# First block: the expert norm's mean products between the output projections, and the first queries tile by tile

## The edit

On TensorE, the mean product of tile j - 1 is issued after output projection j, and that of tile 7 after all. On ScalarE, the square of tile j - 1 stands behind the cuts made for output projection j. Of the first queries, those of the first 128 tokens go over the tiles of `xm` outside and over the four outputs inside; for that the four banks are waited for, and the weights of all four taken, ahead of the first product.

```diff
-            def mean_square(n):
-
-                for k in range(KD):
+            def mean_square(n, ks=range(KD)):
+
+                for k in ks:
                     pe.wait_ge(sem["sq_ready"], n * KD + k + 1)
                     mm = pe.matmul(NORM[:, 0:S], T["ones_d"][:, :], sq[:, k, :], start=(k == 0),
                                    stop=(k == KD - 1))
-                mm.then_inc(sem["norm_full"], 1)
+                    if k == KD - 1:
+                        mm.then_inc(sem["norm_full"], 1)
...
             for j in range(KD):
                 project_halved(G_OUT + j, lambda k: T["m_high"][:, k, :], lambda k: T["m_low"][:, k, :],
                                x_ready(2) if j == 0 else None)
-
-            mean_square(U_NORM)
+                if j >= 1:
+                    mean_square(U_NORM, [j - 1])
+
+            mean_square(U_NORM, [KD - 1])
...
                     for j in range(4):
-                        g = G_PEER + 5 * t + j
-                        bank_free_1(pe, g_free, g)
+                        bank_free_1(pe, g_free, G_PEER + 5 * t + j)
                         if t == 0:
                             taken.append((w.at, w.take(KD)))
+                    turns = [(j, k) for j in range(4) for k in range(KD)]
+                    if t == 0:
+                        turns = [(j, k) for k in range(KD) for j in range(4)]
+                    for j, k in turns:
+                        g = G_PEER + 5 * t + j
                         before, tiles = taken[j]
-                        for k in range(KD):
-                            if j == 0:
-                                pe.wait_ge(sem["xm_ready"], (1 + t) * KD + k + 1)
-                            mm = pe.matmul(G[:, bank(g), 0:P], tiles[k], xm[:, k, cols], start=(k == 0),
-                                           stop=(k == KD - 1))
-                            if k == 0 and t == TT - 1:
-                                w.free(mm, before)
-                        mm.then_inc(g_full, 1)
+                        pe.wait_ge(sem["xm_ready"], (1 + t) * KD + k + 1)
+                        mm = pe.matmul(G[:, bank(g), 0:P], tiles[k], xm[:, k, cols], start=(k == 0),
+                                       stop=(k == KD - 1))
+                        if k == 0 and t == TT - 1:
+                            w.free(mm, before)
+                        if k == KD - 1:
+                            mm.then_inc(g_full, 1)
...
             for j in range(KD):
                 halves_of.ahead(act, G_OUT + j)
-            def updated(k):
-                if k == KD - 1:
-                    act.activation(T["warm"][:, :], T["eps"][:, :], ACT.Sqrt)
-                evacuated_1(act, g_free, G_OUT + k)
-
-            squares(updated)
+                if j >= 1:
+                    evacuated_1(act, g_free, G_OUT + j - 1)
+                    square(j - 1)
+            act.activation(T["warm"][:, :], T["eps"][:, :], ACT.Sqrt)
+            evacuated_1(act, g_free, G_OUT + KD - 1)
+            square(KD - 1)
             root(F_NORM)
```

More of the change, by code:

```diff
@@ L881, in copy_out, with squares, square @@
                 act.activation(out, G[:, bank(g), 0:width], func, **kw).then_inc(g_free[bank(g)], 1)
-            def squares(ready=None):
+            def squares():
                 for k in range(KD):
-                    if ready:
-                        ready(k)
-                    act.activation(sq[:, k, :], x[:, k, :], ACT.Square).then_inc(sem["sq_ready"], 1)
+                    square(k)
+            def square(k):
+                act.activation(sq[:, k, :], x[:, k, :], ACT.Square).then_inc(sem["sq_ready"], 1)
             def next_x(t):
```

## The program it belongs to

```python
def rms_norm(x, w):
    xf = x.astype(jnp.float32)
    y = xf * lax.rsqrt(jnp.mean(xf * xf, axis=-1, keepdims=True) + EPS)
    return (y * w.astype(jnp.float32)).astype(x.dtype)

def peer_ffn(xm, w_query, sub_keys, expert_u, expert_v):
    ...
        q = (xblk @ w_query).reshape(B, TOKEN_BLOCK, N_PEER_HEADS, 2, SUBKEY_DIM)
        s = jnp.einsum('bthpd,hpnd->bthpn', q, sub_keys).astype(jnp.float32)
        vals, idx = lax.top_k(s, PEER_TOPK)
        ...
        u = expert_u[eidx]
    ...

def first_block(...):
    ...
    for l in range(DEPTH):           # DEPTH = 2, 256 tokens, D_MODEL = 1024
        ...
        x = x + g1[:, None, :] * (merged @ w_out[l])
        xf = modulate(rms_norm(x, norm_ffn_w[l]), sh2, sc2)
        x = x + g2[:, None, :] * peer_ffn(xf, w_query[l], sub_keys[l], expert_u[l], expert_v[l])
```

## Where the time went without the edit

| | |
|---|---|
| time, median of 3 | 3498.69 us (3497.84 to 3501.43) |
| span of the profiled execution | 3498.0 us |
| TensorE matmuls busy | 3191.9 us (91%) |
| VectorE busy | 2460.8 us (70%) |
| ScalarE busy | 1664.9 us (48%) |
| GpSimd busy | 1141.5 us (33%) |
| mean granted TensorE clock | 0.979 of full speed |
| chain that ended last, TensorE's share | 40% |

### Its profile

The page is one execution under the profiler, slowest core; times in us unless marked ns, Lnnn a source line. Parts: engine busy times, 40 slices in busy tenths (PEclk is TensorE's granted clock), DMA queues, the critical chain, the costliest instruction groups (busy, mean ns, idle before and its releaser), DMA issues. The chain is left out here.

```text
span 3498.0 us, 48333 instructions
## 1 busy us (share of the span) xinstructions
PE 3191.9 (91%) x16922; PEld 2423.0 (69%) x16922; DVE 2460.8 (70%) x4772; ACT 1664.9 (48%) x3730; POOL 1141.5 (33%) x1243
## 2 busy tenths in 40 slices
PE   6997989998789988899877999999999999999999
PEld 5895444443278944444432788999988888999988
DVE  6776666776667566666675777867687777867686
ACT  3633333333356433333333555666555555766553
POOL 1315667777613076677775000002000000002000
PEclk7999999999999999999999999999999999999999
DMA  7679999999966699999999454444466564444565
GB/s 298 207 273 369 409 409 409 409 409 409 409 231 204 204 386 409 409 409 409 409 409 375 141 186 145 145 134 139 155 186 188 179 184 144 139 139 139 157 187 162
DMA packets 258286, 936.98 MB, mean 268 GB/s; under 512 B 29312, under 2 KB 30720, under 8 KB 257792
## 3 DMA queue, kind: packets, MB, share of 16 engines
q0 software_dynamic: 161280, 587.27, 42.7%
q1 hardware_dynamic: 96768, 346.62, 30.9%
HBM read 932.73 MB, written 1.05 MB: 267 GB/s over the span
## 5 line engine op out<-in xcount | busy, mean ns | idle before, releaser
L824 PE MATMUL M<-rows,diag 128*128 128x512 f32 x2048 | 970.6, 609 | 192.4 <-DMA rows<-in_expert_v_dram,expert 162.7
L1346 DVE CUSTOM_DVE_ANT_0 rows<-rows,G 128x1024 f32<-128x1024 f32 x512 | 616.6, 1219 | 426.0 <-DMA rows<-in_expert_u_dram,expert 341.1
L824 PEld LDWEIGHTS M<-rows,diag 128*128 128x128 f32 x2048 | 364.9, 190 | 746.5 <-DMA rows<-in_expert_v_dram,expert 414.0
L334 DVE TENSOR_TENSOR w_low<-ring,w_high 128x1024 fp32r<-128x1024 f32 x560 | 689.3, 1234 | 267.0 <-ACT w_high L326 247.9
L326 ACT ACTIVATE w_high<-ring 128x1024 fp32r<-128x1024 f32 x560 | 591.0, 1058 | 257.5 <-PE G L417 133.5
L544 POOL DMA_INDIRECT rows<-in_expert_u_dram,expert x512 | 483.9, 945 | 340.3 <-DVE expert L1329 140.1
L544 POOL DMA_INDIRECT rows<-in_expert_v_dram,expert x512 | 484.1, 946 | 183.3 <-issue 120.6
L353 PE MATMUL G<-x_halves,w_high 128*128 128x256 f32 x1360 | 400.0, 294 | 4.3 <-DVE w_low L334 3.9
L356 PE MATMUL G<-x_halves,w_low 128*128 128x256 f32 x1360 | 385.4, 283 | 0.0
L1054 ACT ACTIVATE diag<-const,weight 128x128 f32<-128x128 f32 x512 | 198.2, 394 | 268.9 <-PE M L824 267.8
L355 PE MATMUL G<-x_halves,w_high 128*128 128x256 f32 x1104 | 314.0, 284 | 0.0
(11 more groups left out here) (408 smaller groups left out, 6135.8 us busy)
## 6 DMA issues: line engine op xcount, KB each, us to landing
ring<-in_stream_dram SPq DMA_DIRECT2D x632, 512.0 KB, 3.5
ada_ring<-in_ada_stream_dram POOLq DMA_DIRECT2D x80, 512.0 KB, 4.9
rows<-in_ada_stream_dram POOLq DMA_DIRECT2D x16, 512.0 KB, 16.3
rows<-in_expert_u_dram,expert POOLq DMA_INDIRECT x512, 15.9
rows<-in_expert_v_dram,expert POOLq DMA_INDIRECT x512, 15.9
ada_ring<-in_stream_dram SPq DMA_DIRECT2D x8, 512.0 KB, 5.6
spare<-in_stream_dram SPq DMA_DIRECT2D x6, 512.0 KB, 7.5
sq<-in_stream_dram SPq DMA_DIRECT2D x4, 512.0 KB, 9.5
```

Of the source, the lines that this page charges most:

```text
L334: dve.tensor_tensor(T["w_low"][:, part, :], T["ring"][:, place.slot(chunk, slots), :], T["w_high"][:, part, :].bitcast(F32), ALU.subtract) ...
L824: mm = pe.matmul(M[:, 2 * t + half, :], T["diag"][:, n % 4, :], T["v_rows"][:, n % SLOTS, half * 512:(half + 1) * 512], start=(h == 0 and ...
L1346: dve.tensor_tensor_reduce(row, row, TOKENS, 1.0, 0.0, ALU.mult, ALU.add, T["hid"][:, r, k:k + 1]).then_inc(sem["u_used"], 1)
```

## On the chip

About level: a run takes 0.20% more time than it did.

The kernel takes 3506.54 us (median of 18, 3504.47 to 3511.09), the one before, run beside it, 3499.82 us (3497.77 to 3505.05). The ratio is 1.0020, with a 95% interval of 1.0013 to 1.0027: 7 us slower, between 4.5 and 9.4.

What follows compares the result with a forecast made beforehand. TensorE was taken to bound the output projections. Per layer, norm 0.8 us later plus 2 us of waits, less 1.0 gained by queries, loses 1.8; two layers lose 3.6: 3498.7 + 3.6, say 3502.5 us, range 3496.5 to 3507.

Steps and rivals of the forecast that it cites:

- The products moved ahead: Output projections on TensorE: six of eight mean products, 0.45 us each, move ahead of the last projection's end, delaying it 2.7 us.
- The wait: Five output projections with a cut: the mean product waits 0.4 us for the square behind ScalarE's cut, 2 us together.
- The end of the norm: Behind the last projection: last add and square, 1.14 us, and last product, about 0.6, stand where 3.61 us stood.
- The first queries: First queries, per layer: tile-by-tile order takes back about 1.4 us, copies of four outputs cost 0.4 more: 1.0 us gained.
- the forecast's 2.1 us: First queries' halves, 9.43 and 7.31 us: 2.1 between, about 1.4 recoverable by order, the rest second layer's clock of 0.50.
- The rival: TensorE's idle moments bring clock 0.50 into projections and both layers' queries, 2 us more each; 3507 us with longer waits; chance 0.13.

Runs made afterwards that it cites:

- The norm's part alone: The change with the first queries put back output by output, so only mean products and squares moved against the kernel before: 3507.03 us against 3498.98, ratio 1.0024.
- the second set of the whole change: The whole change measured once more with no edit, against the kernel before: 3507.24 us against 3498.98, ratio 1.0021.

## Looking back

### Why the prediction was right in its mechanism and short in its size

The forecast was 3502.5 us, 3.6 us slower, within a range up to 3507, and most of its chance lay on a difference within 0.2%; measured were 3506.54 us, 6.7 us slower, a ratio of 1.0020, right on that bound. That the time lies inside the range, 0.5 us from its end, is partly luck: the end of 3507 was worked out from falls of the clock that did not come in that form, and what filled the distance were smaller errors in other terms.

**The main cause.** TensorE works its instructions in order and bounds the output projections. Each mean product put between two projections first waited 0.46 us for its square, in five of them, because ScalarE makes that square only behind a cut of 1.06 us which itself starts in the middle of the projection; then it took 0.42 us of TensorE's time. The root of the norm came 3.1 us later in each layer (25.8 us behind VectorE's first add of a projection, before 22.65). With only the mean products and the squares moved the kernel was 8.1 us slower by the medians; with the mean products put back behind all projections, the rest of the change kept, it was level with the kernel before (ratio 0.9994, 0.9985 to 1.0003), and the root was at 22.65 us again.

The Trainium skill (PSUM — Partial Sum Buffer, Engine vs sequencer instructions) says that ScalarE's queue is strictly first in, first out, and that matmuls start and complete in program order. The traces agree: the projection behind a waiting product started at 1190.75, behind the product's 1190.40, though nothing else held it: with the square made sooner, the projections stood 0.46 us closer. ScalarE's square too began only at 1189.95, directly behind the cut, and with the order of the two turned round it ran ahead of the cut.

**The products moved ahead.** The forecast said that no work is removed and that six products of 0.45 us move ahead of the last projection's end. Right: the projections stood 3.30 us apart with a product and no wait between them, 2.88 without, so 0.42 each, 2.5 in all. Placed one projection later, five stand ahead, and the norm cost 0.4 us instead of 0.8.

**The wait.** The forecast had 5 waits of 0.4 us; they were 0.46, 2.3 us a layer. With the squares put ahead of the cuts the waits were gone and the root came 2.3 us sooner; with the products one projection later they were gone as well.

**The end of the norm.** The forecast put 1.7 us where 3.6 stood, a gain of 1.9; measured from the last add to the root it was 1.73 against 3.45, a gain of 1.7. These three terms sum to 3.1 us a layer where the forecast had 2.8: an error of 0.3, twice.

**The first queries, the step that failed.** The forecast said "1.0 us gained" in each layer: 1.4 us of waiting taken back, 0.4 lost because all four outputs are then copied together. At the full clock the sum holds to a tenth, from the first modulated tile to the copy of the scores 9.64 us against 10.71, but by luck, since both terms were off: the waiting was 1.07 us (the 64 products took 7.38 us, before 8.45), and the copies cost nothing more (from the last product's end to the scores' copy 1.63 us in both). The rest of the forecast's 2.1 us was the fall of the clock in the second layer, 0.98 us (9.43 against 8.45).

The gain was also counted as if the full clock were the rule and as if all of it reached the experts' products. In eight of twelve traced layers with the new order the granted clock fell to 0.50 in the queries, and there the gain over the old order with a fall was 0.3 to 0.5 us.

The forecast had no term for the queries of the second half of the tokens. The change takes their four bank waits ahead of their first product, so that TensorE waits 0.67 us for the copy of the first scores, where before it had no idle time; the second half's scores gain 0.15 us at the full clock, not 1.07, and come later than before where the clock falls. The weight loads that those products release lie nearer to the first gather, and the gathered rows landed later behind their issue, which took back 0.3 us by the third product. That the bank waits are what costs the gain is read from the traces; no run left them out.

With only the order of the queries changed the kernel gained 0.7 us in both layers together, by the medians, with an interval that holds zero (ratio 0.9986 to 1.0004), where 2.0 stood in the sum. With 6.3 us for the norm and 0.7 for the queries the sum is 5.6, inside the measured 4.5 to 9.4. Of the 3.1 us between forecast and median, 0.7 are thus the norm's terms, 1.3 the queries', and 1.1 stay open.

**The rival.** The strongest way to a slower kernel was that the new idle moments bring the clock of 0.50 into the projections and through the queries of both layers. It gave nearly the right time, 3507, for the wrong reason: in both traces of the whole change the granted clock was 1.00 throughout the projections that have a mean product between them (237 to 261 us and 1184 to 1208), the second layer's queries ran at the full clock as well, and the fall in the first layer's also came with the norm or the queries left as before. With only the norm's part changed, traced once, the queries of both layers had a fall. And with TensorE's order put back, the loss of the norm was gone, although falls came in the queries of both layers.

What stays open: the two comparisons of the whole change give 6.7 and 8.3 us by the medians, the count from its parts 5.6. The norm's part alone gave 8.1 where its count is 6.3. The intervals cover the differences. A part may be the clock over the whole kernel: the second set of the whole change had a mean granted clock of 0.9785, the kernel before beside it 0.9791, and over 54 executions of the kernel before a clock lower by 0.001 went with some 1.8 us more, so an estimate of 1 us. But the norm part alone had 0.9789, nearly the clock of before, and was over its count all the same. Whether there is something more behind it these runs can't say.

### What to carry to other kernels

On an engine that bounds the stage, a small product moved forward pushes everything behind it back by its own length, and its old place, beside another engine's last steps, may have been partly free: here six of them cost 2.5 us and shortened the end by 1.7, which is a loss before any wait. An in-order engine must not ask for a result of the same step: find in the timeline when the producer really delivers (here 0.46 us too late, behind a cut), and take the result one step later, or let the producer make it ahead of its next wait. When a loop is turned round for one part of the work, look at what its waits do to the next part: waits for banks that are moved ahead of the first product can ask for one that is freed later than that product needs. Count a gain in a stretch whose clock changes at both levels of the clock, and follow it to the next transfer before putting it into the sum.

### What the runs showed of the hardware that was not expected

The granted clock of TensorE fell to 0.50 (1.2 GHz) in the first queries of one layer or both in every trace, in 11 of 16 layers traced. Among them was the second layer of the kernel before, where TensorE had idled for 2.56 us (matmuls ended 1203.64, next 1206.20). The same idle time of 2.56 us stood before the second layer's queries in both traces of the whole change, and there the clock stayed at 1.00. So the length of that gap doesn't decide by itself. How long a fall lasted changed with the execution: from the first modulated tile to the copy of the scores the first layer took 12.60 us in one trace of the whole change and 11.28 in the other, against 9.64 or 9.65 without a fall. The Trainium skill (TensorE: Matmul & The Clock Gate, Part 1: The HAM clock gate) says that the clock's changes depend on a phase that isn't tied to the kernel and so vary from run to run. The two traces of one kernel agree in that they vary; no run here shows the phase.

The rows of the first gather landed later behind its issue where the weight loads ahead of it had begun nearer to it. With loads begun 9.0 us ahead, in the four layers traced with the old order of the queries, the first product on a gathered row came 4.49 to 4.70 us behind the gather; with 8.1 us, in the twelve with the new order, 4.84 to 5.57. It is an association: the two always changed together with the order of the queries.
